# Sample value products: plain fp32 with 32-row stationaries in four column quarters instead of fp32r high and low halves

### Which function is being tuned?

```python
def _dilated_sample(q, kv_new, buf, window, dil):
    ...
    sc = jnp.einsum('bthd,btkhd->bthk', q, kv_g[:, :, :, 0], preferred_element_type=jnp.float32) * (dh ** -0.5)
    ...
    p = jnp.exp(sc - m)
    den = jnp.sum(p, axis=-1, keepdims=True)
    o = jnp.einsum('bthk,btkhd->bthd', p.astype(kv_g.dtype), kv_g[:, :, :, 1], preferred_element_type=jnp.float32) / den
    ...
def _mem_attn(q, kv):
    ...
    o = jnp.einsum('bhtm,bmhd->bthd', p.astype(kv.dtype), kv[:, :, 1])
```

### What does the change do?

Values stay in plain fp32 and are multiplied straight from the load slots; the copies to high and low halves, and the low rows of the probabilities, are gone. Four sequences form a quad: each has 32 stationary columns and writes its own 32 partitions of one bank, and the sets are ordered so that the four sequences take turns. The value loads have nine slots (six of the ring and three more), and a slot is free when its product is done. The masks and turns run once for each quad on 128 partitions.

```diff
+    values, part_end = [], []
+    quads = [range(4 * half, 4 * half + 4) for half in range(2)]
+    for quad in quads:
+        values += [("att", b, g, t) for t in range(TS) for g in (1, 2) for b in quad] + [("att", b, 0, None) for b in quad]
+        part_end.append(len(values) - 1)
+    for quad in quads:
+        values += [("mem", b, k, None) for k in range(MEM // P) for b in quad]
+        part_end.append(len(values) - 1)
...
-        NRING = 6
+        NRING, NVAL = 6, 9
...
+        v_ring = sb(area, "v_ring", [P, NVAL - NRING, AW])
...
-                            sp.wait_ge(s_vl, old - len(sets) + 2)
...
+                        if n >= NVAL:
+                            sp.wait_ge(s_sv, n - NVAL + 1)
+                        elif n >= NRING:
+                            sp.wait_ge(s_sks, n_turns)
...
-                act.activation(v_hi(n), kvring[:, q % NRING, :], ACT.Copy).then_inc(s_vh, 1)
...
-                dve.tensor_tensor(v_lo(n), kvring[:, q % NRING, :], v_hi(n).bitcast(F32), ALU.subtract).then_inc(s_vl, 1)
...
+                        dve.memset(mP[:, :, :, 16:], 0.0)
+                        dve.memset(pm_late[:, :], 0.0).then_inc(s_kr, 1)
...
                     kind, b, g, t = values[n]
+                    quad = slice(32 * (b % 4), 32 * (b % 4) + 32)
                     if n == 0:
-                        pe.wait_ge(s_sc5, 3)
-                        pe.wait_ge(s_sc6, 3)
-                        pe.wait_ge(s_vl, 1)
-                    pe.wait_ge(s_vh, n + 2)
...
+                        pe.wait_ge(s_sc5, 1)
+                        pe.wait_ge(s_sc6, 1)
                     if kind == "att":
-                        out = part_bank(x)[0:64, :]
-                        if (g, t) == (1, 0):
-                            pe.matmul(out, pTn[:, b, :], vS_r[:, 1, :], start=True, stop=False)
-                            pe.matmul(out, pTn[:, b, :], vS_r[:, 2, :], start=False, stop=False)
+                        out = bank[4 + b // 4][quad, :]
                         p = pT[:, b, :] if g == 0 else pTm[b // 4][:, g - 1, b % 4, t, :]
+                        if (g, t, b % 4) == (1, 0, 0):
+                            for x in range(4):
+                                pe.matmul(bank[4 + b // 4][32 * x:32 * x + 32, :], pTn[:, b + x, :], vS[:, 0, :], start=True, stop=False)
                     else:
-                        first = g == 0
-                        out = part_bank(x)[0:32, :]
+                        out = bank[6 + b // 4][quad, :]
                         p = mP[:, g, b, :]
-                    pe.matmul(out, p, v_hi(n), start=first, stop=False)
-                    pe.wait_ge(s_vl, n + 2)
-                    pe.matmul(out, p, v_lo(n), start=False, stop=final).then_inc(s_sv, 1)
+                        pe.wait_ge(s_sc5, 2)
+                    pe.wait_ge(value_sem(n), value_landed(n))
+                    pe.matmul(out, p, value_slot(n), start=(kind == "mem" and g == 0), stop=(n + 4 > part_end[2 * (kind == "mem") + b // 4])).then_inc(s_sv, 1)
```

More of the change, by code:

```diff
@@ L92, in constants @@
     eq = lambda x, n: (x[:, None] == np.arange(n)[None, :]).astype(np.float32)
-    head_att, tok_att = eq(i % HEADS, HEADS), eq(TS * (i // 64) + i // HEADS % TS, NS // 4)
-    head_mem, tok_mem = eq(i % MH, MH), eq(TS * (i // 32) + i % 16 // MH, NS // 2)
+    head_att, tok_att = eq(i % HEADS, HEADS), eq(TS * (i // 32) + i // HEADS % TS, NS // 2)
+    head_mem = eq(i % MH, MH)
+    tok_mem = eq(np.where(i % 32 < 16, TS * (i // 32) + i % 16 // MH, -1), NS // 2)
     twice = eq(i % SH, SH)
@@ L115 @@
 PASS_AT = {1: 0}
-def last_part(y):
-    return 2 * y + 1 if y < BS // 2 else 4 * y - BS // 2 - 1
 def plan():
@@ L284, in plan @@
         sval.append([("sval", n)])
-        sval[-1] += [("sod", x) for x in range(2 * BS) if part_end[x] + 2 == n]
-        sval[-1] += [("soT", y) for y in range(5) if part_end[last_part(y)] + 5 == n]
+        sval[-1] += [("sod", y) for y in range(4) if part_end[y] + 2 == n]
+        sval[-1] += [("soT", y) for y in range(4) if part_end[y] + 5 == n]
     side += [sum(sval[i:i + 8], []) for i in range(0, len(sval), 8)]
@@ L289, in plan @@
     steps = gate_steps(1)
-    for i, x in enumerate([[("sod", 15)], [("soT", 5)], [("sout", 2)], [], [("ssd_setup",)], [("tail",)], [("ssd_dA",)]]):
+    for i, x in enumerate([[("sod", 3)], [("soT", 3)], [("sout", 2)], [], [("ssd_setup",)], [("tail",)], [("ssd_dA",)]]):
         sched += x + steps[i]
@@ L476, in build_program @@
         stage = ExitStack()
[L477 to L483, removed]
         Lm = sb(stage, "Lm", [P, SH, P])
@@ L541, in build_program @@
         sb(area, "pad_q", [P, AW - NS])
-        pm_late = sb(area, "pm_late", [P, 4 * AW], F32R)
+        pm_late = sb(area, "pm_late", [P, 4 * AW])
         unit_r = sb(area, "unit_r", [P, 2 * NS], F32R)
@@ L555, in build_program @@
         area = ExitStack()
[L556 to L560, removed]
+        sb(area, "below_v_ring", [P, 4 * AW])
+        v_ring = sb(area, "v_ring", [P, NVAL - NRING, AW])
         area.close()
@@ L589, in build_program @@
         mrow = soft[:, 0, 1, :]
-        mP = soft_r[:, 1, 2 * CW:].rearrange("p (k b r) -> p k b r", k=2, b=BS)
-        pT = soft_r[:, 1, 0:2 * CW].rearrange("p (b r) -> p b r", b=BS)
+        mP = soft[:, 1, 2:4, :].rearrange("p k (b r) -> p k b r", b=BS)
+        pT = soft[:, 1, 0, :].rearrange("p (b r) -> p b r", b=BS)
         zT = soft[:, 0, 2, 0:P].rearrange("p (i n) -> p i n", i=4)
         odiag = [soft[:, 0, 0:2, :].rearrange("p a n -> p (a n)"), obuf[:, :, :].rearrange("p a c -> p (a c)")[:, AW:2 * AW]]
-        v_last = obuf_r[:, 0:AW]
         turned_rows = softT[:, :, :, :, :].rearrange("p s h k n -> p (s h k n)")
@@ L597, in build_program @@
         prod = turned_rows[:, 1024:2048].rearrange("p (s c) -> p s c", s=2)
-        pTm = [x.rearrange("p (g b t r) -> p g b t r", g=2, b=4, t=TS) for x in (turned_r[:, :], pm_late[:, :])]
+        pTm = [pm_late[:, 1024 * half:1024 * half + 1024].rearrange("p (g b t r) -> p g b t r", g=2, b=4, t=TS) for half in range(2)]
         sTn = obuf[0:NS, :, :].rearrange("p a c -> p (a c)")[:, 0:NG * 256].rearrange("p (g n) -> p g n", g=NG)
-        pTn = rows_r[0:NG * NS, 0:AW].rearrange("p (b r) -> p b r", b=BS)
+        pTn = rows[0:NG * NS, 0, :].rearrange("p (b r) -> p b r", b=BS)
         sstat = soft[:, 0, 3, 0:16]
@@ L830, in build_program @@
         s_sb = sem("s_sb")
-        s_vh = sem("s_vh")
+        s_vr = [sem(f"s_vr{i}") for i in range(NVAL - NRING)]
         s_sc5 = sem("s_sc5")
@@ L860, in build_program @@
         s_tls = sem("s_tls")
-        s_vl = sem("s_vl")
         s_xc = sem("s_xc")
@@ L909, in fraw_of, with key_loads, value_slot, value_sem @@
             return fraw_a if c % 2 == 0 else fraw_b
+        def key_loads(i):
+            return len(range(i, len(sets), NRING))
         def kv_loads(i):
[L913 to L927, removed]
+            return 16 * (key_loads(i) + len(range((i - len(sets)) % NRING, len(values), NVAL)))
+        def value_slot(n):
+            r = n % NVAL
+            return kvring[:, (len(sets) + r) % NRING, :] if r < NRING else v_ring[:, r - NRING, :]
+        def value_sem(n):
+            r = n % NVAL
+            return s_kv[(len(sets) + r) % NRING] if r < NRING else s_vr[r - NRING]
+        def value_landed(n):
+            r = n % NVAL
+            return 16 * (n // NVAL + 1 + (key_loads((len(sets) + r) % NRING) if r < NRING else 0))
+        def probs_turned(eng, half):
+            def put(dst, src):
+                return eng.activation(dst, src, ACT.Copy) if half == 0 else eng.tensor_copy(dst, src)
+            hb = slice(4 * half, 4 * half + 4)
+            put(pT[:, hb, :], bank[5 + half][:, 0:P].rearrange("p (b r) -> p b r", b=4))
+            put(pTn[:, hb, :], bank[3 + half][0:NG * NS, 0:P].rearrange("p (b r) -> p b r", b=4))
+            for t in range(TS):
+                src = bank[5 + half][:, P:3 * P].rearrange("p (g b r) -> p g b r", g=2, b=4)[:, :, :, 8 * t:8 * t + 8]
+                ins = put(pTm[half][:, :, :, t, 8 * t:8 * t + 8], src)
+            return ins
         def prev_slot(b):
@@ L1088, in _ @@
                 elif s[0] in ("skey", "sval") and s[1] < len(sets):
-                    q = s[1] + (len(sets) if s[0] == "sval" else 0)
+                    n = s[1]
                     kv = int(s[0] == "sval")
[L1091 to L1100, removed]
-                            sp.wait_ge(s_vl, old - len(sets) + 2)
+                    kind, b, g, t = (values if kv else sets)[n]
+                    if not kv:
+                        dst, landed, old = kvring[:, n % NRING, :], s_kv[n % NRING], n - NRING
+                        if n in (4, 5):
+                            sp.wait_ge(s_add, 1)
+                    else:
+                        dst, landed, old = value_slot(n), value_sem(n), len(sets) - NRING + n
+                        if n >= NVAL:
+                            sp.wait_ge(s_sv, n - NVAL + 1)
```

(78 more changed lines are left out.)

### What does the profiler show before the change?

One profiled execution on the slowest core, in us unless ns is written; L12 is line 12 of the kernel. 1 busy time (PEld: TensorE's weight loads), 2 busy tenths in 40 slices (PEclk: granted clock), 3 DMA queues, 4 the chain that ended last, 5 costly groups with the idle time before them and its releaser, 6 DMA issues.

```text
span 2188.3 us, 35605 instructions
## 1 busy us (share of the span) xinstructions
PE 2043.4 (93%) x14571; PEld 1944.9 (89%) x14571; DVE 1056.1 (48%) x2058; ACT 805.3 (37%) x1730; POOL 238.7 (11%) x358
## 2 busy tenths in 40 slices
PE   5999999999999999999999789999999978979997
PEld 4899999999889999999999689768999978979997
DVE  5214676525553535353356852564443466454523
ACT  5223444223533333324643111554445463122202
POOL 1001121100001010112222000001111111100000
PEclk9999999999999999999999887999999989989998
DMA  6211233201111111112275763574232435554422
GB/s 209 87 60 60 61 101 95 84 28 51 37 53 49 53 49 63 59 65 88 71 230 190 215 192 117 179 250 143 96 128 78 168 135 173 186 164 153 137 86 103
DMA packets 166995, 248.77 MB, mean 114 GB/s; under 512 B 19702, under 2 KB 114614, under 8 KB 166806
## 3 DMA queue, kind: packets, MB, share of 16 engines
q1 hardware_dynamic: 144576, 179.51, 26.3%
q0 software_dynamic: 22256, 66.98, 8.6%
HBM read 179.74 MB, written 66.70 MB: 113 GB/s over the span
## 4 chain that ended last, share of the span: by engine, by line
PE 75%; DVE 10%; ACT 7%; issue 4%; DMA 4%; SPq 0%; POOL 0%; DVEq 0%; ACTq 0%; POOLq 0%
PE bank L2277 18%; PE bank L2278 18%; PE bank L2279 18%; PE bank L2473 2%; DMA acc<-acc_T 2%; DVE w_lo L1710 2%; PE bank L2448 2%; PE bank L2431 1%; PE bank L2697 1%; PE bank L2409 1%; ACT soft L1511 1%; DVE softT L1969 1%; PE bank L2512 1%; ACT Lm L1637 1%; PE bank L2538 1%
## 5 line engine op out<-in xcount | busy, mean ns | idle before, releaser
L2277 PE MATMUL bank<-w_hi,hT_hi 128*128 128x256 f32 (+1 forms) x1848 | 533.3, 289 | 1.6 <-DVE hT_lo L2147 1.6
L2278 PE MATMUL bank<-w_lo,hT_hi 128*128 128x256 f32 (+1 forms) x1848 | 521.5, 282 | 0.0
L2279 PE MATMUL bank<-w_hi,hT_lo 128*128 128x256 f32 (+1 forms) x1848 | 520.8, 282 | 0.0
L2277 PE MATMUL bank<-hT_hi,w_hi 128*128 128x352 f32 x1344 | 458.1, 341 | 6.1 <-DVE acc L2124 5.7
L2278 PE MATMUL bank<-hT_lo,w_hi 128*128 128x352 f32 x1344 | 445.3, 331 | 0.0
L2279 PE MATMUL bank<-hT_hi,w_lo 128*128 128x352 f32 x1344 | 445.0, 331 | 0.0
L2277 PEld LDWEIGHTS bank<-w_hi,hT_hi 128*128 128x128 f32 (+1 forms) x1848 | 346.2, 187 | 3.3 <-issue 1.8
L2279 PEld LDWEIGHTS bank<-w_hi,hT_lo 128*128 128x128 f32 (+1 forms) x1848 | 347.4, 188 | 0.7
L2278 PEld LDWEIGHTS bank<-w_lo,hT_hi 128*128 128x128 f32 (+1 forms) x1848 | 346.2, 187 | 0.8
L2277 PEld LDWEIGHTS bank<-hT_hi,w_hi 128*128 128x128 f32 x1344 | 264.2, 197 | 9.3 <-DVE acc L2124 6.3
L2278 PEld LDWEIGHTS bank<-hT_lo,w_hi 128*128 128x128 f32 x1344 | 264.6, 197 | 1.4
(11 more groups left out here) (437 smaller groups left out, 3159.8 us busy)
## 6 DMA issues: line engine op xcount, KB each, us to landing
w_raw<-in_w_in SPq DMA_DIRECT2D x96, 512.0 KB, 4.7
kvring<-in_cache_win_kv SPq DMA_DIRECT2D x144, 256.0 KB, 3.5
feat_T<-fstage POOLq DMA_DIRECT2D x40, 528.0 KB, 3.4
fstage<-feat_T SPq DMA_DIRECT2D x16, 528.0 KB, 4.4
kvring<-in_cache_mem_kv SPq DMA_DIRECT2D x32, 256.0 KB, 3.5
xc<-feat_T SPq DMA_DIRECT2D x8, 1024.0 KB, 5.3
o_rows<-obuf POOLq DMA_DIRECT2D x48, 132.0 KB, 2.0
mo<-o_rows SPq DMA_DIRECT2D x24, 264.0 KB, 3.9
```

Of the source, the lines that this page charges most:

```text
L2277: pe.matmul(out, xh(k), wh(k), start=(k == 0), stop=False)
L2278: pe.matmul(out, xh(k), wl(k), start=False, stop=False)
L2279: ins = pe.matmul(out, xl(k), wh(k), start=False, stop=(k == nk - 1))
```

### How fast was the old version?

| what | before |
|---|---|
| median of three runs | 2184.31 us (2182.64 to 2186.98) |
| span of the profiled execution | 2188.3 us |
| TensorE matmul busy | 2043.4 us, 93% |
| VectorE busy | 1056.1 us, 48% |
| ScalarE busy | 805.3 us, 37% |
| chain that ended last | PE 75%, DVE 10%, ACT 7%, issue 4%, DMA 4% |

### What did the forecast say?

The value stage was taken as bound by loads, 86 us at 288 GB/s, over TensorE's 32 + 42 + 6 = 80 us; a stage of about 85 us in place of 100 saves 15 us, giving 2170 us, range 2160 to 2198.

### What happened to the run time?

New time over old: 0.9931, so faster.

The changed kernel takes 2171.39 us (median, 2168.38 to 2177.31), the kernel before 2185.64 us beside it; the ratio is 0.9931 with a 95% interval of 0.9907 to 0.9955. That is faster by 14 us.

What follows compares the result with a forecast made beforehand.

Steps and rivals of the forecast that it cites:

- Splits pace the stage before: Value stage before: each set costs ScalarE 626 ns and VectorE 686 ns, an undisturbed pair of fp32r products about 0.45 us.
- A plain fp32 product alone costs 0.88 us: Value stage, TensorE: a 512-column plain fp32 call costs about 0.88 us alone, 96 calls 85 us against 44 us before.
- The quarters overlap twofold, 0.44 us a product and 42 us in all: Value stage, TensorE: if column quarters overlap like the score products, a call costs 0.44 us, all 96 about 42 us.
- The loads bind the stage at 288 GB/s, 86 us: Value stage after: the loads need 24.7 MB, 86 us at 288 GB/s, a little less with three more slots filled ahead.
- 15 us saved in the stage are saved at the end, since TensorE sets the order afterwards: After the value stage: the 15 us saved there reach the kernel's end, since TensorE sets the order afterwards.
- The other side, 2207 us if quarters don't overlap: Value stage: without overlap TensorE needs 32 + 85 + 6 = 123 us, kernel near 2207 us; chance of slower 0.19.

### Why was the prediction right?

The forecast was a gain of about 15 us from a value stage that shrinks from 100 to about 85 us. Measured: 14 us, ratio 0.9931 (0.9907 to 0.9955), and a stage of 80 us.

**The main cause.** The split passes of ScalarE and VectorE paced the stage before, and the change takes them away: with these passes cut to a quarter of their columns in the kernel before, it took 2179.91 us (0.9974 of the kernel before), and the stage fell from 100 to 90 us. That is about half of the gain. The other half needs two more parts of the change. TensorE's value work is cheaper, 21 in place of 44 us, but that counts only with the splits gone: with TensorE's low product alone left out of the kernel before, the time stayed at 1.0021 of before. And it rests on the four column quarters: with the sets in an order in which consecutive products mostly share a quarter, the time was 1.0010 of before, the whole gain lost, with TensorE busy for 99.66 of 100 us. Last, it needs the three further load slots: without them the changed kernel took 2206.91 us, slower than before. That the cheaper products make up the rest is read from the traces and not from a run of their own. Eight groups of eight value sets stand between gate steps, and one run of 24 sets has no gate step in it; from the kernel before with short passes to the changed kernel, the eight groups fall from 36 to 30 us together and the run of 24 from 22 to 18 us. A part of this may be the granted clock, which over the stage is 0.93 before, 0.94 with the short passes and 0.98 after.

**Splits pace the stage before** (626 and 686 ns a set against 0.45 us for TensorE's pair): right. TensorE's weight loads waited 27 us for the two passes before; after the change no such wait is left.

**A plain fp32 product alone costs 0.88 us** (two instructions of 0.44 us each for 512 columns): right. In one quarter the instructions stand 0.43 us apart. The Trainium skill, "FP8 and Floating Point Precision", section "TensorE Precision Notes", says that true FP32 makes four passes through the array; the trace shows two instructions for a product, which together take nearly four times the 0.22 us of one fp32r product.

**The quarters overlap twofold, 0.44 us a product and 42 us in all**: this term was mis-sized. The overlap of two was read from score products on 64 rows, which have only two places in the array. With four quarters it is fourfold: four products in 0.89 us, 0.22 us each, some 21 us for all 96 where their data is there (an estimate: 96 times 0.22 us). The Trainium skill, "TensorE: Matmul & The Clock Gate", section "Measured speedup vs the span model", gives 2.38 times for three column tiles; here four tiles, in fp32, give close to four times (0.86 us alone, 0.22 us each). The error of 20 us cost the forecast little, because TensorE then waited 20 us for loads. That the sum still came out near is luck.

**The loads bind the stage at 288 GB/s, 86 us**: right that the stage waits for loads, 20 us of it, and at 303 GB/s in 80 us the size was near. But the reason was too simple. One rate does not bind the whole stage. In the run of 24 value sets without a gate step between them the loads reached 372 GB/s with the DMA engines taken throughout (share 1.02), and 13 of the 20 us of waits lie there; three more slots did not shorten this run (17.7 and 18.2 us). Everywhere else TensorE takes eight sets at a burst between the gate products, and a set that doesn't fit into the slots ahead of a burst pays the round trip from release to landing. With six value slots in place of nine the kernel took 2206.91 us, slower than before; with twelve it took 2165.19 us, and the bursts of eight fell from 30 to 24 us together. The prediction saw the three further slots only as loads fetched a little earlier; without them there is no gain.

**15 us saved in the stage are saved at the end, since TensorE sets the order afterwards**: right. To a point behind the stage the profiled executions differ by 18 us, and by the same 18 us at their ends; the medians differ by 14 us.

**The other side, 2207 us if quarters don't overlap**: not met as priced. The order that mostly denies the overlap gave 2188.86 us, since products at a change of sequence still overlap; what it costs with no overlap at all, no run shows. The strong danger lay elsewhere, in the slots, and wasn't named.

### What carries over to other kernels?

When products have a stationary of 32 columns, let consecutive ones write different column quarters: in plain fp32 that bought back the dearer format here, and with it the passes that split the operand. Price such a change by its next limit too, burst by burst and not by one average rate for the stage: an engine that takes its data in bursts of eight sets needs slots for a whole burst, and six slots in place of nine turned a gain of 14 us into a loss of about 18 us (0.8%). Buffers that a removed pass leaves behind may have been holding data ahead; count them before they go. For the run of 24 sets more slots brought nothing; the DMA engines were full there already. Cheaper work on the busiest engine brings nothing while another engine feeds it too slowly; shorten the feeder first and look again.

### What did the runs show of the hardware that was not expected?

Four plain fp32 products of 512 columns on four column quarters start within 0.02 us of each other, and the next four can follow 0.88 us later: 0.89 us for four, against 0.86 us for one by itself. Their weight loads overlap as well: after the change eight loads of 32 columns, two for each quarter, took 0.16 us together:

```profile
1440.22 0.16 PEld L2538 LDWEIGHTS bank<-kvring,pm_late 128*32 128x32 f32 x8 [0.22 <-issue]
```

Loads of half as many rows took the DMA engines nearly as long as whole ones. They landed hardly sooner (3.9 against 4.8 us), and late in the run of 24 value sets both filled the DMA engines (shares 1.02 and 1.05), whole loads at 367 GB/s and half loads at 199 GB/s:

```profile
1410.00:1420.00 10.00, 10.00 (x38) 2.29 (x36) 2.25 (x2) 0.00 (x0) 0.00 (x0) 0.94 1.02 367
```

```profile
1414.50:1424.50 10.00, 9.94 (x38) 2.41 (x37) 2.00 (x2) 0.00 (x0) 0.00 (x0) 0.89 1.05 199
```

And 128 columns in place of 512 shortened ScalarE's pass only from 626 to 308 ns and VectorE's from 686 to 289 ns.
